# Query products by input tile in a hybrid streaming-encoder block

## The chip, the cores and the metric

The kernel runs on all 8 cores of one Trainium2 chip. Each core computes its own 256 of the 2048 frames; nothing is exchanged between cores. The metric is the device time in microseconds of the slowest core.

## What is computed

One block of a streaming encoder over 2064 frames (16 meta tokens and 2048 inputs) of width 1024. Everything is in float32.

```python
z = rmsnorm(h, norm1_g[l]) @ w_in[l]
q = z[..., :o_k]; k = z[..., o_k:o_v]; v = z[..., o_v:o_f]
f_logit = z[..., o_f:o_p] + b_f[l]
u = z[..., o_p:]
a = forgetting_attention(q, k, v, f_logit)          # 8 heads of 64
p = multiscale_pool(u, w_pool[l], pool_scale[l])    # windows 2, 4, 8, 16
h = h + jnp.concatenate([a, p], axis=-1) @ w_out[l]
up = causal_dwconv(rmsnorm(h, norm2_g[l]) @ w_up[l], conv_w[l], conv_b[l])
h = h + (jax.nn.silu(gate) * val) @ w_down[l]
y = rmsnorm(h, normf_g)
```

`rmsnorm` is a product with a gain per channel and a division by the root mean square over the channels. The kernel multiplies by the gain first, runs the matrix product, and scales the product by the factor afterwards.

## The kernel before

Every float32 operand of a large product is split into a high half (`_hi`, written by ScalarE as a rounding copy) and a low half (`_lo`, what is left, a subtraction on VectorE, for some weights on GpSimd). A product is then three matmuls: high by high, high by low, low by high (`PASSES`, L61).

The work of the first 60 us, with which the change deals:

- **Queries.** `project` (L1448) makes unit u. Units 0 to 3 are the four query tiles of 128 columns; each runs over the 8 channel tiles `KT` of the core's own 292 columns `xo` (260 of them used), so 24 matmuls a unit, into banks 0 to 3. A unit's weights are one 512 KB load `w_q[m]` that holds one group of 128 output columns for all 8 channel tiles. The first two (`HALVED`) come as two halves of 256 KB.
- **Pooling products.** Units 4 to 7 (`w_u`, 24 matmuls each on 292 columns) use banks 4, 5, 0 and 1.
- **Values.** `values(b)` (L1478) runs over blocks of frame tiles. Block 0 has three tiles and two column halves e, so six value units of 24 matmuls. All units with e = 0 come first. Units with e = 0 need the value weights v0 and v1, and units with e = 1 need v2 and v3. Later blocks have four units each.
- **Statistics.** ScalarE squares an input (`squares`), VectorE adds the squares (`add_squares`), TensorE sums them over the partitions (`stats`, L1465), VectorE makes the mean (L1034), ScalarE the root (`roots`, L729), and VectorE the reciprocal (L1036). Part 0 is the core's own columns, part 1 is value block 0, and so on.
- **Queues.** All loads are issued by SyncE in one written order (L514 to L552). A load into a buffer that was used before waits for the low half of what was in it. ScalarE, VectorE and GpSimd each run a list written out by hand (L803 to L846, L1144 to L1188, L574 onwards), strictly in that order. GpSimd has nothing to do between 2.3 us and 48.9 us.
- **Warm-up.** `WARM` = 19 matmuls on a tile of ones (L1651) run from 1.12 us, before any input has landed.

The value units of block 0 wait so (L1482 to L1488):

```python
                    if t == 0:
                        for i in (2 * e, 2 * e + 1):
                            pe.wait_ge(*lo_sem(AT["v", i]))
                    if v >= 4:
                        pe.wait_ge(v_out, v - 3)
                    else:
                        pe.wait_ge(proj_out, v + 3)
```

After these come seven more value blocks, the keys, attention with eight heads, the output product and the MLP.

Of the kernel before, what the change touches and what calls it, by code (L numbers as in the profile page):

```python
# [118 lines left out]
def lo_on_vector(i):  # L119

    return i < STAGED or i >= LATE

# [68 lines left out]
EARLY_ITEMS = 5  # L191
HALVED = 2
WARM = 19

# [34 lines left out]
def encoder_block(nc, i_, out):  # L229
    with ExitStack() as ctx:  # L230
# [3 lines left out]
        def sem(name):  # L234
            return ctx.enter_context(nc.semaphore(name))
# [100 lines left out]
        first_landed = [sem(f"first_landed{x}") for x in range(2 * HALVED)]  # L336
        first_hi, first_lo = sem("first_hi"), sem("first_lo")
        xo_landed, x_landed = ([sem(f"{n}{half}") for half in range(2)] for n in ("xo_landed", "x_landed"))
        xk_landed = [sem(f"xk_landed{s}") for s in range(KEY_RAW)]
# [90 lines left out]
        def used(i):  # L430

            kind, n = STREAM[i]
            return {"q": (proj_done, Q_UNIT + n + 1), "u": (proj_done, U_UNIT + n + 1), "pool": (map_done, GROUPS),
                    "out": (out_done, n + 1), "gate": (up_done, 2 * n + 1), "value": (up_done, 2 * n + 2),
                    "down": (dn_done, n + 1)}[kind]
# [27 lines left out]
        def _(sp):  # L463
# [14 lines left out]

            def load_own(half):
                k0, k1 = HALVES[half]  # L480
                sp.dma_start(xo_raw[:, k0:k1, :], i_["xq"][:, k0:k1, :]).then_inc(xo_landed[half], 16)

# [78 lines left out]
        def _(pool):  # L561
# [12 lines left out]
            for t, value in ((ident, 0.0), (mask, 0.0), (tri, 1.0)):  # L574
# [92 lines left out]
        def _(act):  # L667
# [24 lines left out]
            def landed(part, half):  # L692
                act.wait_ge(xo_landed[half] if part == 0 else x_landed[half], 16 * max(1, part))

# [109 lines left out]
            x_hi(0, 0)  # L804
            first_split_hi(0, 0)
            x_hi(0, 1)
            first_split_hi(0, 1)
            for half in range(2):
                first_split_hi(1, half)
            act.wait_ge(small_landed, 16)  # L810
            split_hi(AT["q", 2])
            squares(0, 0)
            squares(0, 1)
            split_hi(AT["q", 3])
            split_hi(AT["u", 0])
            split_hi(AT["u", 1])
            roots(0)
            x_hi(1, 0)
            x_hi(1, 1)
            split_hi(AT["u", 2])  # L820
            squares(1, 0)
            squares(1, 1)
            split_hi(AT["u", 3])
            split_hi(AT["v", 0])
            split_hi(AT["v", 1])
            roots(1)
# [168 lines left out]
        def _(dve):  # L995
# [16 lines left out]
            def key_x_lo(x):  # L1012
# [4 lines left out]
                                               ALU.mult, ALU.subtract).then_inc(xklo_done, 1)  # L1017

            def add_squares(part):
# [9 lines left out]
            def factors(part):  # L1029
# [4 lines left out]
                nc.vector.tensor_scalar(factor, stat_ps[:, 0:n], 1.0 / D, EPS, ALU.mult, ALU.add).then_inc(mean_done, 1)  # L1034
                dve.wait_ge(root_done, part + 1)
                nc.vector.reciprocal(factor, factor).then_inc(rstd_done, 1)  # L1036
# [107 lines left out]
            dve.wait_ge(gains_landed, 16)  # L1144
            x_lo(0, 0)
            first_split_lo(0, 0)
            x_lo(0, 1)
            first_split_lo(0, 1)
            for half in range(2):
                first_split_lo(1, half)  # L1150
            dve.wait_ge(small_landed, 16)
            split_lo(AT["q", 2])
            add_squares(0)
            split_lo(AT["q", 3])
            split_lo(AT["u", 0])
            split_lo(AT["u", 1])
            factors(0)
            queries_out(0)
            x_lo(1, 0)
            queries_out(1)  # L1160
            x_lo(1, 1)
            queries_out(2)
            split_lo(AT["u", 2])
            queries_out(3)
            split_lo(AT["u", 3])
            add_squares(1)
            pools_out(0)
            split_lo(AT["v", 0])
            split_lo(AT["v", 1])
            pools_out(1)  # L1170
            factors(1)
            dve.wait_ge(consts, 6)
# [6 lines left out]
            for b in range(BLOCKS):  # L1179
                if b:  # L1180
                    factors(b + 1)
# [256 lines left out]
        def _(pe):  # L1438
            def split_products(dst, w, w0, moving, ks, first=True, last=True):
# [6 lines left out]
                return mm  # L1446

            def project(u, i, c0):  # L1448

                w, w0 = weights(i)  # L1450
                if i >= HALVED:
                    pe.wait_ge(*lo_sem(i))
                if u >= 6:

                    pe.wait_ge(proj_out, u - 5)
                for k in range(KT):
                    if u < HALVED and k in (HALVES[0][0], HALVES[1][0]):
                        pe.wait_ge(first_lo, 2 * u + 1 + k // HALVES[1][0])
                    if u == 0:
                        pe.wait_ge(xlo_done, k + 1)  # L1460
# [200 lines left out]
            stats(1)  # L1661
            for b in range(BLOCKS):
# [101 lines left out]
def host(inputs):  # L1764
# [10 lines left out]
    def channel_tiles(w):  # L1775
# [6 lines left out]
    shared = {  # L1782
        "w_k": channel_tiles(w_in[:, AW:2 * AW]), "w_q": channel_tiles(w_in[:, 0:AW]),
        "w_u": channel_tiles(w_in[:, o_p:]),
# [58 lines left out]
```

## Time and profile before

| | |
|---|---|
| median of 3 runs | 563.69 us |
| lowest, highest | 563.49, 593.14 us |
| the profiled execution | 559.18 us |
| its slowest core's span (core 2) | 557.5 us |
| spans of cores 0 to 7 | 554.4, 557.1, 557.5, 556.8, 555.8, 555.9, 553.8, 556.5 us |
| mean granted clock of cores 0 to 7 | 0.995, 0.992, 0.991, 0.995, 0.997, 0.995, 0.995, 0.993 |
| busy share of TensorE, VectorE, ScalarE, GpSimd (core 2) | 97%, 72%, 56%, 14% |

A span runs from the first to the last instruction of one core. The profiled execution took 559.18 us, 1.7 us more than its longest span; the runs without a profile had their median 4.5 us higher. Times in the trace are from the start of a core's span. A granted clock of 1.00 is 2.4 GHz, 0.50 is 1.2 GHz. "Releaser" is what a waiting instruction waited for last. Loads are issued in one place and land later; a "landing" is the time from issue until the data is there.

### The profile page before, as it was taken

The numbers are of one execution on the slowest core, as the hardware profiler recorded it, in microseconds if no ns is written. First come the engines' busy times: TensorE is split into PE (matmuls) and PEld (weight loads), VectorE is DVE, ScalarE is ACT, GpSimd is POOL, SyncE is SP. The second block draws the span as 40 slices with busy tenths as digits, with TensorE's granted clock in tenths as the row PEclk, the third lists the DMA queues.
The fourth block names the chain that finished last, engine by engine and source line by source line (L and its number), as shares of the span: only waits on it lengthen the run. The fifth ranks groups of instructions, "written<-read, shape, count | busy, mean of one in ns | idle before, by whom it ended". The sixth has DMA issues, their size and how long they took to land.

```text
span 557.5 us, 10269 instructions; the slowest of 8 cores (553.8 to 557.5 us)
## 1 busy us (share of the span) xinstructions
PE 543.3 (97%) x3874; PEld 520.1 (93%) x3874; DVE 403.6 (72%) x752; ACT 309.5 (56%) x608; POOL 80.1 (14%) x62
## 2 busy tenths in 40 slices
PE   6999999999999999999999999999999999999994
PEld 5999999999999999999999989999999999999993
DVE  3788577886376545466667765979899988898862
ACT  5656567773765231077878766663345434434434
POOL 1000000001794001054555320000000000000000
PEclk9899999999999999999999999999999999999998
DMA  8962245452353430311322174737577765655402
GB/s 227 322 196 58 81 127 108 121 138 48 75 139 94 122 73 9 87 40 40 83 71 43 36 189 127 216 119 216 170 213 194 208 184 180 185 188 186 155 1 75
DMA packets 28528, 71.66 MB, mean 129 GB/s; under 512 B 2752, under 2 KB 15168, under 8 KB 27840
## 3 DMA queue, kind: packets, MB, share of 16 engines
q1 hardware_dynamic: 28480, 71.01, 45.5%
q8 instruction: 31, 0.51, 0.4%
q14 instruction: 17, 0.14, 0.1%
HBM read 65.72 MB, written 1.05 MB: 120 GB/s over the span
## 4 chain that ended last, share of the span: by engine, by line
PE 95%; DMA 2%; DVE 1%; ACT 1%; SPq 0%; issue 0%; DVEq 0%; ACTq 0%
PE bank L1443 47%; PE bank L1493 18%; PE bank L1734 10%; PE bank L1616 8%; PE bank L1607 3%; PE bank L1560 3%; PE bank L1606 3%; DMA xo_raw<-in_xq 2%; PE bank L1577 1%; PE bank L1475 1%; PE bank L1544 1%; PE bank L1746 1%; PE bank L1570 1%; PE bank L1590 0%; DVE xo_lo L1008 0%; ACT h L971 0%
## 5 line engine op out<-in xcount | busy, mean ns | idle before, releaser
L1493 PE MATMUL bank<-WV_hi,xT_hi 128*128 128x260 f32 x272 | 78.4, 288 | 0.0
L1493 PE MATMUL bank<-WV_hi,xT_lo 128*128 128x260 f32 x272 | 76.9, 283 | 0.0
L1493 PE MATMUL bank<-WV_lo,xT_hi 128*128 128x260 f32 x272 | 76.7, 282 | 0.0
L772 ACT ACTIVATE prob<-bank,gate 128x260 f32<-128x260 f32 (+3 forms) x136 | 55.2, 423 | 37.3 <-PE bank L1607 16.3
L1616 PE MATMUL bank<-prob,V 128*65 128x260 f32 (+3 forms) x272 | 68.0, 333 | 0.0
L1443 PE MATMUL bank<-xk_hi,WK_hi 128*128 128x416 f32 (+1 forms) x160 | 56.6, 354 | 0.0
L1443 PE MATMUL bank<-xk_lo,WK_hi 128*128 128x416 f32 (+1 forms) x160 | 55.6, 347 | 0.0
L1443 PE MATMUL bank<-xk_hi,WK_lo 128*128 128x416 f32 (+1 forms) x160 | 55.5, 347 | 0.0
L1493 PEld LDWEIGHTS bank<-WV_hi,xT_hi 128*128 128x128 f32 x272 | 51.2, 188 | 0.2
L1493 PEld LDWEIGHTS bank<-WV_lo,xT_hi 128*128 128x128 f32 x272 | 51.1, 188 | 0.2
L1493 PEld LDWEIGHTS bank<-WV_hi,xT_lo 128*128 128x128 f32 x272 | 51.2, 188 | 0.0
L1606 PE MATMUL bank<-Q,K 128*128 128x260 f32 (+3 forms) x136 | 46.4, 342 | 0.0
L1560 PE MATMUL bank<-Q,K 128*128 128x260 f32 (+3 forms) x136 | 44.9, 335 | 0.0
L727 ACT ACTIVATE xk_hi<-raw,small 128x416 fp32r<-128x416 f32 (+1 forms) x40 | 24.9, 639 | 34.4 <-PE bank L1443 21.4
L1343 DVE SCALAR_TENSOR_TENSOR cv<-up,small,cv 128x256 f32<-128x256 f32 x84 | 40.6, 485 | 2.9
L1016 DVE SCALAR_TENSOR_TENSOR xk_lo<-raw,small,xk_hi 128x416 fp32r<-128x416 f32 (+1 forms) x40 | 27.5, 714 | 19.5 <-ACT xk_hi L727 19.4
L1443 PE MATMUL bank<-xg_hi,slot_a_hi 128*128 128x260 f32 x136 | 38.8, 285 | 0.0
L1443 PE MATMUL bank<-xg_lo,slot_a_hi 128*128 128x260 f32 x136 | 38.5, 283 | 0.0
L1443 PE MATMUL bank<-xg_hi,slot_a_lo 128*128 128x260 f32 x136 | 38.3, 281 | 0.0
L1607 PE MATMUL bank<-Q,K 128*128 128x260 f32 (+3 forms) x136 | 37.9, 279 | 0.0
L960 ACT ACTIVATE hid_hi<-cv 128x256 fp32r<-128x256 f32 x21 | 8.8, 418 | 50.7 <-DVE cv L1354 50.7
L604 POOL TENSOR_TENSOR K<-K 64x2064 fp32r<-64x2064 f32 x7 | 32.3, 4617 | 31.0 <-ACT K L763 30.9
(248 smaller groups left out, 1627.4 us busy)
## 6 DMA issues: line engine op xcount, KB each, us to landing
raw_late<-in_w_gate SPq DMA_DIRECT2D x21, 512.0 KB, 4.6
raw_late<-in_w_value SPq DMA_DIRECT2D x21, 512.0 KB, 4.7
raw_late<-in_w_down SPq DMA_DIRECT2D x21, 512.0 KB, 4.5
x_raw<-in_xb SPq DMA_DIRECT2D x14, 512.0 KB, 5.4
raw<-in_xk SPq DMA_DIRECT2D x32, 208.0 KB, 3.4
K<-K SPq DMA_DIRECT2D x8, 516.0 KB, 4.2
raw_late<-in_w_out SPq DMA_DIRECT2D x5, 512.0 KB, 5.9
raw_first<-in_w_u SPq DMA_DIRECT2D x4, 512.0 KB, 13.8
```

The lines of the kernel that those rows point to most:

```text
L604: nc.gpsimd.tensor_tensor(K1[h % 2][rows, :], K32[rows, h // 2, :], K2[h % 2][rows, :].bitcast(F32), ALU.subtract).then_inc(klo_done, 1)
L727: nc.scalar.activation(to.hi[:, 0:n], key_raw(x), ACT.Copy, scale=const("g1", k)).then_inc(xkhi_done, 1)
L772: nc.scalar.activation(prob[s % PROBS][:, c0:QN], score_ps[s % 3][:, c0:QN], ACT.Exp, scale=SCALE, bias=gate[:, n, h:h + 1]).then_inc(exp_ ...
L1016: nc.vector.scalar_tensor_tensor(to.lo[:, 0:n], key_raw(x), const("g1", k), to.hi[:, 0:n].bitcast(F32), ALU.mult, ALU.subtract).then_inc(x ...
L1343: nc.vector.scalar_tensor_tensor(sets(to[:, :]), sets(up[w][:, :])[:, :, tap:SET + tap], t[tap], sets(to[:, :]), ALU.mult, ALU.add).then_i ...
L1443: mm = nc.tensor.matmul(dst, w.part(a)[:, w0 + k * P:w0 + (k + 1) * P], moving(b, k), start=first and x == 0 and y == 0, stop=last and x = ...
L1493: mm = nc.tensor.matmul(v_ps[v % 4][:, 0:VH], x.part(a)[:, k, cols], WV.part(c)[:, w0:w0 + VH], start=k == 0 and y == 0, stop=k == KT - 1 ...
L1560: mm = nc.tensor.matmul(ps[:, c0:QN], K2[h % 2][:, k0:k0 + P], Q2[:, h, c0:QN], start=True, stop=True)
L1606: nc.tensor.matmul(ps[:, c0:QN], K2[h % 2][:, k0:k0 + P], Q2[:, h, c0:QN], start=True, stop=False)
L1607: mm = nc.tensor.matmul(ps[:, c0:QN], K1[h % 2][:, k0:k0 + P], Q1[:, h, c0:QN], start=False, stop=True)
L1616: nc.tensor.matmul(o_ps[h % 2][0:VD, c0:QN], V32[:, n, h, :], prob[s % PROBS][:, c0:QN], start=n == 0, stop=True, skip_group_check=True).t ...
L1734: mm = nc.tensor.matmul(y_ps[n][:, :], hid[j % 2].part(a)[:, t * SET:(t + 1) * SET], w.part(b)[:, c * HALF:(c + 1) * HALF], start=False, s ...
```

## The change

Query products now run with the channel tile outermost. For each channel tile k, all four query tiles get their three matmuls, and banks 0 to 3 are filled side by side. The weights `w_q` are laid out anew so that one 512 KB load holds two channel tiles for all 512 query columns. `xo` is loaded in four parts of two channel tiles (292 KB each), between the weight loads. Only the first weight load is still halved. All pooling weights are loaded before the second part of the constants and before the first value input. ScalarE's and VectorE's lists are rewritten to match. The low halves of u2, u3, v0 and v1 move from VectorE to GpSimd. The warm-up matmuls are gone. The query units are scaled by VectorE in one row after the factor is there. The statistics of value block 0 (`stats(1)`) move from ahead of the value units to behind the second of six. A split or load waits for `q_used`, which counts pairs of channel tiles done.

```diff
-    return i < STAGED or i >= LATE
+    return i >= LATE or i < STAGED and i not in EARLY_POOL
-HALVED = 2
-WARM = 19
+HALVED = 1
+EARLY_POOL = [AT["u", 2], AT["u", 3], AT["v", 0], AT["v", 1]]
...
             load_own(0)
             load_first(0, 0)
-            load_own(1)
             load_first(0, 1)
-            for half in range(2):
-                load_first(1, half)
+            for g in range(1, KT // 2):
+                load_own(g)
+                load_weights(AT["q", g])
+            for i in range(AT["u", 0], AT["v", 0]):
+                load_weights(i)
             sp.dma_start(small[:, gains.stop:], i_["small"][:, gains.stop:]).then_inc(small_landed, 16)
-            for i in range(HALVED, AT["u", 2]):
-                load_weights(i)
             load_x(0, 0)
             load_x(0, 1)
-            for i in range(AT["u", 2], AT["k", 0]):
+            for i in range(AT["v", 0], AT["k", 0]):
                 load_weights(i)
...
+            for i in EARLY_POOL:
+                split_lo(i)
...
+            def queries():
+
+                for k in range(KT):
+                    i = AT["q", k // 2]
+                    w, _ = weights(i)
+                    if i < HALVED:
+                        pe.wait_ge(first_lo, k + 1)
+                    else:
+                        pe.wait_ge(*lo_sem(i))
+                    pe.wait_ge(xlo_done, k + 1)
+                    for m in range(PAIRS):
+                        w0 = k % 2 * AW + m * P
+                        for y, (a, b) in enumerate(PASSES):
+                            mm = nc.tensor.matmul(sets(own_ps[Q_UNIT + m][:, 0:QN]), w.part(a)[:, w0:w0 + P],
+                                                  sets(xo.part(b)[:, k, :])[:, :, REACH:SU], start=k == 0 and y == 0,
+                                                  stop=k == KT - 1 and y == 2)
+                        if k == KT - 1:
+                            mm.then_inc(proj_done, 1)
+                    if k % 2 and k < KT - 1:
+                        mm.then_inc(q_used, 1)
...
             def values(b):
                 pe.wait_ge(xlo_done, KT * (b + 2))
                 for v in range(units_before(b), units_before(b + 1)):
+                    if v == 2:
+                        stats(1)
...
-            pe.wait_ge(ones_set, 1)
-            for _ in range(WARM):
-                nc.tensor.matmul(turn_ps[:, 0:P], ones[:, :], ones[:, :], start=True, stop=True)
             pe.wait_ge(consts, 6)
             pe.wait_ge(ones_set, 8)
-            for m in range(PAIRS):
-                project(Q_UNIT + m, AT["q", m], REACH)
-                if m == 2:
-                    stats(0)
+            queries()
+            stats(0)
             for g in range(GROUPS):
                 project(U_UNIT + g, AT["u", g], 0)
-            stats(1)
             for b in range(BLOCKS):
                 values(b)
```

Two places of the instruction order matter below. The first is VectorE around the factor of value block 0, before. `rstd` is the factor of the block's frames, `WV_lo<-raw_first0` and `raw_first1` are the low halves of v2 and v3, `u32` are the pooling units:

```order
L1026 TENSOR_TENSOR x_sq<-x_sq 128x544 [waits add_done]
L1062 TENSOR_TENSOR u32<-bank4,rstd_own 128x292 [waits proj_done]
L1000 TENSOR_TENSOR WV_lo<-raw0,WV_hi 128x1040 [waits w_hi]
L1000 TENSOR_TENSOR WV_lo<-raw1,WV_hi 128x1040 [waits w_hi]
L1062 TENSOR_TENSOR u32<-bank5,rstd_own 128x292 [waits proj_done]
L1034 TENSOR_SCALAR rstd<-bank6 128x272 [waits stats_done]
L1036 RECIPROCAL rstd<-rstd 128x272 [waits root_done]
...
L1062 TENSOR_TENSOR u32<-bank0,rstd_own 128x292 [waits proj_done]
L1000 TENSOR_TENSOR WV_lo<-raw_first0,WV_hi 128x1040 [waits w_hi]
L1000 TENSOR_TENSOR WV_lo<-raw_first1,WV_hi 128x1040 [waits w_hi]
```

The same place now:

```order
L1047 TENSOR_TENSOR x_sq<-x_sq 128x544 [waits add_done]
L1087 TENSOR_TENSOR u32<-bank5,rstd_own 128x292 [waits proj_done]
L1055 TENSOR_SCALAR rstd<-bank6 128x272 [waits stats_done]
L1061 RECIPROCAL rstd<-rstd 128x272 [waits root_done]
...
L1087 TENSOR_TENSOR u32<-bank0,rstd_own 128x292 [waits proj_done]
L1014 TENSOR_TENSOR WV_lo<-raw_first0,WV_hi 128x1040 [waits w_hi]
L1014 TENSOR_TENSOR WV_lo<-raw_first1,WV_hi 128x1040 [waits w_hi]
```

The low halves of v0 and v1 have left this list. Those of v2 and v3 stand where they stood, behind the instruction that waits for the statistics of block 0. The second place is TensorE at the start of the values, before (each row is the first matmul of a value unit, or belongs to the statistics; the rest of the 24 is left out):

```order
L1475 MATMUL bank6<-x_sq,ones 128x272 [waits mean_done,add_done]
L1475 MATMUL bank6<-x_sq,ones 128x272
L1493 MATMUL bank2<-WV_hi,xT0_hi 128x260 [waits w_lo_dve,proj_out,xlo_done]
...
L1493 MATMUL bank3<-WV_hi,xT0_hi 128x260 [waits proj_out]
...
L1493 MATMUL bank4<-WV_hi,xT0_hi 128x260 [waits proj_out]
...
L1493 MATMUL bank5<-WV_hi,xT0_hi 128x260 [waits proj_out,w_lo_dve]
```

And now:

```order
L1536 MATMUL bank2<-WV_hi,xT0_hi 128x260 [waits w_lo_pool,proj_out,xlo_done]
...
L1536 MATMUL bank3<-WV_hi,xT0_hi 128x260 [waits proj_out]
...
L1516 MATMUL bank6<-x_sq,ones 128x272 [waits mean_done,add_done]
L1516 MATMUL bank6<-x_sq,ones 128x272
L1536 MATMUL bank4<-WV_hi,xT0_hi 128x260 [waits proj_out]
...
L1536 MATMUL bank5<-WV_hi,xT0_hi 128x260 [waits proj_out,w_lo_dve]
```

The statistics have moved from ahead of the first value unit to ahead of the third. The fourth unit (bank5) still waits for VectorE's low halves of v2 and v3.

## Rows read from the trace of the kernel before

**Rows 1.** The page, chain that ended last, by engine.

```profile
PE 95%; DMA 2%; DVE 1%; ACT 1%; SPq 0%; issue 0%; DVEq 0%; ACTq 0%
```

**Rows 2.** Timeline, TensorE of core 2: start us, us, what [idle before <-releaser].

```profile
1.12 6.37 PE L1652 MATMUL bank<-ones 128*128 128x128 f32 x38 [1.12 <-DVE eps L1130]
10.86 0.36 PE L1443 MATMUL bank<-xo_hi,first_hi 128*128 128x260 f32 x1 [3.37 <-DVE first_lo L1141]
...
14.79 0.59 PE L1443 MATMUL bank<-xo_hi,first_hi 128*128 128x260 f32 x1 [1.79 <-DVE first_lo L1141]
...
23.93 1.14 PE L1475 MATMUL bank<-xo_sq,ones 128*128 128x292 f32 x4
...
27.84 0.30 PE L1443 MATMUL bank<-xo_hi,first_hi 128*128 128x292 f32 x1
```

**Rows 3.** Stretches, core 2: us, busy and (count) of PE, PEld, DVE, ACT, POOL; clock.

```profile
14.50:18.50 4.00, 3.71 (x17) 3.72 (x18) 2.67 (x5) 3.78 (x6) 0.00 (x0) 0.50 0.99 310
```

**Rows 4.** Chain in order of time, core 2: start us, us, what.

```profile
14.79 9.31 PE bank L1443 x60
...
40.90 0.92 PE bank L1475 x4
41.82 17.32 PE bank L1493 x144
```

**Rows 5.** The same chain, core 6.

```profile
13.48 7.59 PE bank L1443 x60
```

**Rows 6.** Core 5: timeline of TensorE, and a stretch behind its idle time.

```profile
11.23 0.56 PE L1443 MATMUL bank<-xo_hi,first_hi 128*128 128x260 f32 x1 [4.18 <-DVE first_lo L1141]
...
11.30:14.10 2.80, 2.80 (x12) 2.57 (x12) 1.82 (x5) 2.40 (x6) 0.00 (x0) 0.50 1.03 384
```

**Rows 7.** SyncE's queue, core 2: start us, us, issues.

```profile
1.25 0.42 SPq L481 DMA_DIRECT2D xo_raw<-in_xq  x1
1.71 0.42 SPq L512 DMA_DIRECT2D raw<-in_w_q  x1
...
6.69 1.50 SPq L477 DMA_DIRECT2D raw_first<-in_w_q  x2
...
14.76 1.53 SPq L477 DMA_DIRECT2D raw<-in_w_v  x2
```

**Rows 8.** Loads issued in short stretches (1.2, 1.7, 6.6, 7.5, 14.7 us): KB, us to landing.

```profile
xo_raw<-in_xq SPq DMA_DIRECT2D x1, 584.0 KB, 6.2
...
raw<-in_w_q SPq DMA_DIRECT2D x1, 256.0 KB, 7.0
...
raw_first<-in_w_q SPq DMA_DIRECT2D x1, 512.0 KB, 8.5
...
raw_first<-in_w_q SPq DMA_DIRECT2D x1, 512.0 KB, 9.8
...
raw<-in_w_v SPq DMA_DIRECT2D x1, 520.0 KB, 14.8
```

**Rows 9.** Groups by form, 0 to 60 us: xcount | busy us, mean ns.

```profile
L1000 DVE TENSOR_TENSOR first_lo<-raw_first,first_hi 128x1024 fp32r<-128x1024 f32 x6 | 7.1, 1216 | 0.5 <-ACT first_hi L689 0.5
...
L689 ACT ACTIVATE first_hi<-raw_first 128x1024 fp32r<-128x1024 f32 x6 | 6.2, 1050 | 1.1 <-PE bank L1443 0.9 <-DMA raw_first<-in_w_q 0.2
...
L1008 DVE SCALAR_TENSOR_TENSOR xo_lo<-xo_raw,small,xo_hi 128x292 fp32r<-128x292 f32 x8 | 3.6, 519 | 7.7 <-ACT xo_hi L714 7.7
```

**Rows 10.** Timeline, VectorE of core 2.

```profile
41.86 0.44 DVE L1034 TENSOR_SCALAR rstd<-bank 128x272 f32<-128x272 f32 x1 [1.75 <-PE bank L1475]
...
46.50 2.38 DVE L1000 TENSOR_TENSOR WV_lo<-raw_first,WV_hi 128x1040 fp32r<-128x1040 f32 x2
```

**Rows 11.** GpSimd's low halves later on: duration ns min/median/max, starts, forms.

```profile
L566 POOL TENSOR_TENSOR slot_a_lo<-raw,slot_a_hi x3: 2377/2397/2416, 274.3 to 300.7; 128x1024 fp32r<-128x1024 f32 x3
```

**Rows 12.** VectorE L1016, whole span, then 153 to 172 us: ns min/median/max.

```profile
L1016 DVE SCALAR_TENSOR_TENSOR xk_lo<-raw,small,xk_hi x40: 622/651/1137, 134.8 to 215.5; 128x416 fp32r<-128x416 f32 x32, 128x400 fp32r<-128x400 f32 x8
...
L1016 DVE SCALAR_TENSOR_TENSOR xk_lo<-raw,small,xk_hi x11: 641/809/1137, 153.6 to 170.2; 128x416 fp32r<-128x416 f32 x11
```

More of the change, by code:

```diff
@@ L336, in encoder_block @@
         first_landed = [sem(f"first_landed{x}") for x in range(2 * HALVED)]
-        first_hi, first_lo = sem("first_hi"), sem("first_lo")
-        xo_landed, x_landed = ([sem(f"{n}{half}") for half in range(2)] for n in ("xo_landed", "x_landed"))
+        first_hi, first_lo, q_used = sem("first_hi"), sem("first_lo"), sem("q_used")
+        xo_landed, x_landed = ([sem(f"{n}{part}") for part in range(parts)]
+                               for n, parts in (("xo_landed", KT // 2), ("x_landed", 2)))
         xk_landed = [sem(f"xk_landed{s}") for s in range(KEY_RAW)]
@@ L432, in used @@
             kind, n = STREAM[i]
-            return {"q": (proj_done, Q_UNIT + n + 1), "u": (proj_done, U_UNIT + n + 1), "pool": (map_done, GROUPS),
+            return {"q": (q_used, n + 1) if n < KT // 2 - 1 else (proj_done, Q_UNIT + PAIRS), "u": (proj_done, U_UNIT + n + 1), "pool": (map_done, GROUPS),
                     "out": (out_done, n + 1), "gate": (up_done, 2 * n + 1), "value": (up_done, 2 * n + 2),
@@ L477, in load_weights, with load_own @@
                 sp.dma_start(raw[s][:, 0:width(i)], i_["w_" + kind][n]).then_inc(raw_landed[s], 16)
-            def load_own(half):
-                k0, k1 = HALVES[half]
-                sp.dma_start(xo_raw[:, k0:k1, :], i_["xq"][:, k0:k1, :]).then_inc(xo_landed[half], 16)
+            def load_own(g):
+                sp.dma_start(xo_raw[:, 2 * g:2 * g + 2, :], i_["xq"][:, 2 * g:2 * g + 2, :]).then_inc(xo_landed[g], 16)
             def load_x(b, half):
@@ L692, in landed, with own_hi @@
             def landed(part, half):
-                act.wait_ge(xo_landed[half] if part == 0 else x_landed[half], 16 * max(1, part))
+                if part:
+                    act.wait_ge(x_landed[half], 16 * part)
+                else:
+                    for g in (2 * half, 2 * half + 1):
+                        act.wait_ge(xo_landed[g], 16)
+            def own_hi(g):
+                act.wait_ge(xo_landed[g], 16)
+                for k in (2 * g, 2 * g + 1):
+                    nc.scalar.activation(xo.hi[:, k, :], xo_raw[:, k, :], ACT.Copy, scale=const("g1", k)) \
+                        .then_inc(xhi_done, 1)
             def squares(part, half):
@@ L803, in _ @@
             act.wait_ge(gains_landed, 16)
-            x_hi(0, 0)
+            own_hi(0)
             first_split_hi(0, 0)
-            x_hi(0, 1)
             first_split_hi(0, 1)
-            for half in range(2):
-                first_split_hi(1, half)
-            act.wait_ge(small_landed, 16)
+            own_hi(1)
+            split_hi(AT["q", 1])
+            own_hi(2)
             split_hi(AT["q", 2])
             squares(0, 0)
+            own_hi(3)
+            split_hi(AT["q", 3])
             squares(0, 1)
-            split_hi(AT["q", 3])
             split_hi(AT["u", 0])
             split_hi(AT["u", 1])
+            split_hi(AT["u", 2])
             roots(0)
+            split_hi(AT["u", 3])
+            act.wait_ge(small_landed, 16)
             x_hi(1, 0)
             x_hi(1, 1)
-            split_hi(AT["u", 2])
+            split_hi(AT["v", 0])
+            split_hi(AT["v", 1])
             squares(1, 0)
             squares(1, 1)
-            split_hi(AT["u", 3])
-            split_hi(AT["v", 0])
-            split_hi(AT["v", 1])
             roots(1)
@@ L1017, in key_x_lo, with own_lo @@
                                                ALU.mult, ALU.subtract).then_inc(xklo_done, 1)
+            def own_lo(g):
+                for k in (2 * g, 2 * g + 1):
+                    dve.wait_ge(xhi_done, k + 1)
+                    nc.vector.scalar_tensor_tensor(xo.lo[:, k, :], xo_raw[:, k, :], const("g1", k),
+                                                   xo.hi[:, k, :].bitcast(F32), ALU.mult, ALU.subtract) \
+                        .then_inc(xlo_done, 1)
             def add_squares(part):
@@ L1027, in add_squares, with means @@
                                             ALU.add).then_inc(add_done, 1)
-            def factors(part):
+            def means(part):
                 factor = normed(part)[4]
@@ L1034, in factors @@
                 nc.vector.tensor_scalar(factor, stat_ps[:, 0:n], 1.0 / D, EPS, ALU.mult, ALU.add).then_inc(mean_done, 1)
+            def factors(part):
+                factor = normed(part)[4]
                 dve.wait_ge(root_done, part + 1)
@@ L1144, in _ @@
             dve.wait_ge(gains_landed, 16)
-            x_lo(0, 0)
+            own_lo(0)
             first_split_lo(0, 0)
-            x_lo(0, 1)
             first_split_lo(0, 1)
-            for half in range(2):
-                first_split_lo(1, half)
-            dve.wait_ge(small_landed, 16)
+            own_lo(1)
+            split_lo(AT["q", 1])
+            own_lo(2)
             split_lo(AT["q", 2])
-            add_squares(0)
+            own_lo(3)
             split_lo(AT["q", 3])
             split_lo(AT["u", 0])
+            add_squares(0)
             split_lo(AT["u", 1])
+            means(0)
             factors(0)
             queries_out(0)
+            queries_out(1)
+            queries_out(2)
+            queries_out(3)
+            dve.wait_ge(small_landed, 16)
             x_lo(1, 0)
-            queries_out(1)
             x_lo(1, 1)
[L1162 to L1165, printed above, removed]
+            pools_out(0)
             add_squares(1)
-            pools_out(0)
-            split_lo(AT["v", 0])
-            split_lo(AT["v", 1])
             pools_out(1)
+            means(1)
             factors(1)
@@ L1180, in _ @@
                 if b:
+                    means(b + 1)
                     factors(b + 1)
@@ L1446, in split_products @@
                 return mm
+            def queries():
[4 more added lines that the diff above has]
+                        pe.wait_ge(first_lo, k + 1)
+                    else:
+                        pe.wait_ge(*lo_sem(i))
[10 more added lines that the diff above has]
+                        mm.then_inc(q_used, 1)
             def project(u, i, c0):
                 w, w0 = weights(i)
-                if i >= HALVED:
-                    pe.wait_ge(*lo_sem(i))
+                pe.wait_ge(*lo_sem(i))
                 if u >= 6:
@@ L1456, in project @@
                 for k in range(KT):
[L1457 to L1460, printed above, removed]
                     mm = split_products(sets(own_ps[u % 6][:, 0:SETS * (SU - c0)]), w, w0,
@@ L1782, in host @@
     shared = {
-        "w_k": channel_tiles(w_in[:, AW:2 * AW]), "w_q": channel_tiles(w_in[:, 0:AW]),
+        "w_k": channel_tiles(w_in[:, AW:2 * AW]),
+        "w_q": w_in[:, 0:AW].reshape(KT // 2, 2, P, AW).transpose(0, 2, 1, 3).reshape(KT // 2, P, 2 * AW),
         "w_u": channel_tiles(w_in[:, o_p:]),
```

## The prediction, as it was put on record

> **What bounds the kernel now.** I read the page first. The chain that ended last is TensorE for 95% [rows 1], so only what moves TensorE counts. A change to the first 60 us reaches the end only as the time at which TensorE starts the work behind it. I take that point as the end of value block 0. Then TensorE's timeline [rows 2]: 3.37 us idle until 10.86 us behind the warm-up, 12 query matmuls, 1.79 us idle, a restart at 14.79 us, and the pooling units from 27.84 us. From 14.79 us on it hardly pauses. Then the granted clock: from 14.5 to 18.5 us it was 0.50, so 1.2 GHz [rows 3]. TensorE had been idle for most of the time between 7.5 and 14.8 us before that. Core 6 did the same 60 matmuls at 2.4 GHz in 7.59 us, core 2 in 9.31 us [rows 4, 5]. So a spell at the low level cost core 2 1.72 us. The pooling units end at 40.90 us, the statistics of block 0 take 0.92 us, and the six value units run without a pause from 41.82 us for 17.32 us, 2.89 us each [rows 4]. Value block 0 thus ends 0.92 + 17.32 = 18.24 us behind the pooling units, at 59.14 us.
>
> **The front: when the pooling units start.** I need landing times for the new order. The loads are issued far ahead and land in order, so I read a curve of KB landed in order, from issue plus landing time [rows 7, 8]: 588 KB (gains and half of xo) at 1.25 + 6.2 = 7.4 us; 844 KB at 1.71 + 7.0 = 8.7; 2823 KB (w_q2) at 6.69 + 8.5 = 15.2; 3335 KB (w_q3, issued half through the row of two at 7.45) at 17.2; 6991 KB (v0) at 14.76 + 14.8 = 29.6. On it the new order lands the first half of w_q0 (552 KB) at about 7.2 us, q1 with its xo (1612 KB) at 12.2, q2 (2416 KB) at 14.2, q3 (3220 KB) at 16.7, u3 (5268 KB) at 23.8, all of x_raw (6471 KB) at 27.8.
>
> A 512 KB weight costs ScalarE 1.05 us and then VectorE 1.22 us, one behind the other; a tile of xo 0.52 us on VectorE [rows 9]. A half of q0 costs half of this, so TensorE starts near 8.6 us instead of 10.86. The second pair of channel tiles is ready at 12.2 + 2.3 = 14.5 us. The third is ready near 16.6: ScalarE takes 1.05 us to 15.3 us, VectorE 1.22 more. The fourth is ready near 19.4, since a squaring and the last xo lie ahead of it on ScalarE (18.1 us). A pair is 24 matmuls: 2.9 us at 2.4 GHz as in a value unit, 5.2 us at the pace of core 2's slow stretch (0.217 us a matmul).
>
> The warm-up is gone, so the first 24 matmuls run at 1.2 GHz, I assume: 8.6 to 13.8 us. That costs nothing, because pair two is not there until 14.5; if that cover were gone it would be 2.3 us. With the clock up by then the queries run 14.5, 17.4, 20.3, 23.2 us. `stats(0)` then needs VectorE's sum of squares, which follows the low half of u0, at about 23.4 us. Its 0.9 us bring the pooling units to start at 24.3 us; with a late rise of the clock, 25.5. I take 24.6 against 27.84: **-3.2 us** (bounds -4.2, with no slow matmul and data 1 us sooner, and -2.3).
>
> By the Trainium skill, TensorE: Matmul & The Clock Gate, section "What's actually happening", the array starts throttled and activity lifts it, which speaks against taking the warm-up away; by that rule the 2.3 us above would be a loss wherever data did not wait. By the rows it is covered, and the sum stays.
>
> **The moved low halves.** Two of the four were in VectorE's queue ahead of work that TensorE needs. On GpSimd one costs 2.40 us instead of 1.22 [rows 9, 11]. u2 (ready for it at 23.3 us) and u3 (26 to 29) are needed at 31 and 34 us. v0 and v1 follow ScalarE's high halves at 31 and 32 us: x_raw at 27.8 plus its eight tiles, then 1.05 each. GpSimd ends near 35.9. TensorE ends the pooling units at 24.6 + 13.06 = 37.7 us (13.06 is 40.90 - 27.84). That leaves 1.8 us.
>
> Rivalry for SBUF is the unknown. VectorE's key splits, two inputs from SBUF, took 0.651 us in the median, 0.809 while GpSimd ran its pooling windows, and up to 1.137 [rows 12], longer by up to about one GpSimd instruction. GpSimd's four take 2.4 us each now and meet VectorE's low halves of x_raw and u1. If each only stretches by a quarter, the 1.8 us hold it: 0. If VectorE's x_raw tiles stand behind two whole ones, they end near 39.7 instead of 32: 2.0 us of TensorE waiting. I take +0.6, nearer to the median row than to the largest.
>
> In a sentence by itself: the Trainium skill, SBUF — State Buffer, section "SBUF: two separate sides", has an exclusive lock held for the whole instruction between GpSimd and a VectorE instruction with two SBUF inputs; by that rule the term would be 2.0, and the rise to 1.137 agrees better with it than with a share.
>
> **The new wait.** This is the term on which I rest most. VectorE's mean for block 0 waits for `stats(1)`, and v2 and v3 stand behind it in VectorE's list. Before, the statistics ran ahead of all value units: mean at 41.86, v3's low half done at 46.50 + 2.38 = 48.88 us [rows 10], 7.06 us behind the statistics' end at 41.82. Unit four started at 41.82 + 3 x 2.89 = 50.5, 1.6 us later. Nothing waited. Now the statistics run behind unit two. Unit three covers 2.89 us of the 7.06, and unit four stands still for the rest, 7.06 - 2.89 = **+4.2 us**. It doesn't depend on when the block begins, and VectorE has no other work there: it has finished its sums at about 36.5 us and idles to 44. Behind it ScalarE's copies of values are free by 53 us (unit five would start at 54), so nothing further is late.
>
> **The clock behind the wait.** TensorE is idle 4.2 us in the middle of its densest work. The nearest row is core 5: after 4.18 us idle it ran at 0.50, 12 matmuls in 2.8 us, until about 14.2 us [rows 6]. Core 2's spell cost 1.72 us. Bounds: 0 (core 6 waited for the same data at the start and did its 60 matmuls at full pace [rows 5]), and 3.0, core 2's 1.72 and core 5's 12 slow matmuls at 0.10 each in one. I take **+1.7 us**.
>
> **Sum.** -3.2 + 0.6 + 4.2 + 1.7 = +3.3 us, on the profiled 559.18 us: 562.5. The median of the runs shown lies 4.5 us above the profiled one; the edits don't touch what lies between, so I add +3.3 to 563.69: **567.0 us**. Everything behind block 0 runs as before: the second value block is fed at about 57 us and starts near 61. The loads it needs wait for squares at about 33 and 34 us and land well before 47.
>
> **Rivals.**
> (A) The forecast: the wait opens and outweighs the front, +1.5 to +5 us. Chance 0.60.
> (B) The front pays for the wait: pooling units start at 23.6 us or sooner and the clock stays up. -4.2 + 4.2 + 0 = 0, so 563.7 (562 to 565). For it: the data allows 24.3, less one for early landings, and the 1.2 GHz matmuls are under a wait. Against: `stats(0)` waits for the sum of squares. Chance 0.22.
> (C) GpSimd and VectorE block each other whole: 2.0 in place of 0.6, and the clock at its bound of 3.0, gives -3.2 + 2.0 + 4.2 + 3.0 = +6.0, 569.7 (568.5 to 572). Chance 0.13.
> (D) Slower by over 2%: the clock stays at 1.2 GHz behind the wait. Each matmul then costs 0.217 in place of 0.120 us, and +11.3 us in all needs 8 us more than the forecast, so 83 further matmuls, about 18 us at the low level: 575. Core 2's whole loss of 1.72 us is only 18 such matmuls. Chance 0.03.
> (E) Faster by over 2%, below 552.4 us: no term gives it; even without the wait the sum is -3.2 - 0 us. A shape I don't see: 0.01. The last 0.01 goes to something else that costs little.
>
> **The numbers.** 567.0 us is A's time. The range 562.5 to 571 leaves out the lower tail of B (0.07), the upper of C (0.04), D and E: 0.15 in all. Within 2% (about what a measurement can tell from no change) lie A, B, C: 0.96; slower 0.03, faster 0.01.
>
> **What would show each step.** Front: the first query matmul near 8.6 us, the pooling units from about 24.6. Clock: 0.50 at the start, over before 15 us. GpSimd's v1 done before TensorE's first value unit; a wait there points to rivalry. New wait: about 4.2 us idle on TensorE ahead of the fourth value unit, released by VectorE's WV_lo (L1014), with a wait of VectorE at L1055 for the statistics. After it a stretch at 0.50. Value block 0 ends near 62.4 us on the slowest core. I'm wrong if there is no wait at the fourth unit, or if the first value unit waits by more than 2 us.

## The result and the profile after

The changed kernel took 567.91 us in the median of 11 runs (567.43 to 569.78). The kernel before had 563.08 us in the median of 10 runs on the same chip (562.02 to 567.03). The ratio is 1.0086 [1.0072, 1.0100], with the 95% interval in brackets: slower by 0.7 to 1.0%, 4.8 us by the ratio. The profiled execution took 567.91 us. Its slowest core is core 3 with a span of 566.1 us, against 557.5 us for core 2 before. (Some executions of either kernel and of the variants have a pair of cores or more at a lower granted clock and take 2 to 13% longer; they are left out of every median and comparison here, and where that leaves few runs, the number left is given.)

The page of after, the chain that ended last by engine; it answers to [rows 1]:

```profile
PE 92%; DVE 2%; DMA 2%; ACT 1%; issue 1%; SPq 1%; ACTq 0%; DVEq 0%
```

TensorE still bounds the kernel, but 3 points of its share have gone to other engines. The waits of TensorE on core 3 in the first 80 us (waited for: us in total, times, longest) show where:

```profile
PE bank L1486 <- DVE first_lo L1166: 8.4, 1, 8.4
PE bank L1536 <- DVE WV_lo L1014: 4.3, 1, 4.3
PE bank L1516 <- DVE xo_sq L1047: 2.5, 1, 2.5
```

The first is the start. The second stands ahead of the fourth value unit. The third stands ahead of `stats(0)`; before, core 2 had nothing like it [rows 2]. The chain of core 3 in order of time (start us, us, what), which answers to [rows 4]:

```profile
21.32 1.30 DVE xo_sq L1047
...
22.64 2.80 DVE xo_sq L1047
...
25.49 1.49 PE bank L1516 x4
26.98 13.63 PE bank L1468 x96
40.60 5.76 PE bank L1536 x48
46.37 0.93 PE bank L1516 x4
...
52.04 2.31 DVE WV_lo L1014 x2
...
54.44 10.42 PE bank L1536 x72
64.87 0.43 PE bank L1516 x2
```

Value block 0 ends at 64.87 us, 5.7 us later than before. Behind it core 3 needs 566.1 - 64.87 = 501.2 us, where core 2 needed 557.5 - 59.14 = 498.4 us. VectorE's timeline on core 3 (start us, us, line, what [idle before <-releaser]), which answers to [rows 10]:

```profile
21.24 4.19 DVE L1047 TENSOR_TENSOR xo_sq<-xo_sq 128x1168 f32<-128x1168 f32 x2
...
31.36 7.75 DVE L1022 SCALAR_TENSOR_TENSOR xT_lo<-x_raw,small,xT_hi 128x272 fp32r<-128x272 f32 x8
...
47.32 0.44 DVE L1055 TENSOR_SCALAR rstd<-bank 128x272 f32<-128x272 f32 x1 [5.52 <-PE bank L1516]
...
51.96 2.38 DVE L1014 TENSOR_TENSOR WV_lo<-raw_first,WV_hi 128x1040 fp32r<-128x1040 f32 x2
```

VectorE idles 5.52 us for the statistics and only then gets to v2 and v3, whose low halves end at 54.34 us. The first two rows are longer than their work: `lows_vector` below has the same rows at 2.17 and 3.39 us. GpSimd's timeline has its low halves beside them:

```profile
22.06 2.75 POOL L566 TENSOR_TENSOR first_lo<-raw_first,first_hi 128x1024 fp32r<-128x1024 f32 x1 [19.76 <-ACT first_hi L692]
28.98 2.39 POOL L566 TENSOR_TENSOR first_lo<-raw_first,first_hi 128x1024 fp32r<-128x1024 f32 x1 [4.17 <-ACT first_hi L692]
33.27 5.12 POOL L566 TENSOR_TENSOR WV_lo<-raw,WV_hi 128x1040 fp32r<-128x1040 f32 x2 [1.90 <-ACT WV_hi L692]
```

The source line L1022 in 28 to 41 us (duration ns min/median/max) answers to [rows 12]:

```profile
L1022 DVE SCALAR_TENSOR_TENSOR xT_lo<-x_raw,small,xT_hi x8: 489/495/2679, 31.4 to 38.6; 128x272 fp32r<-128x272 f32 x8
```

Most of the eight take 0.49 us as they do alone. The longest takes 2.68 us, 2.19 us more, nearly one of GpSimd's 2.4 us.

The clock, in stretches of core 3 (us, busy and count of PE, PEld, DVE, ACT, POOL; granted clock):

```profile
20.00:30.00 10.00, 7.54 (x49) 7.01 (x49) 8.88 (x6) 4.47 (x8) 3.76 (x2) 0.81 1.01 325
...
54.00:56.00 2.00, 1.56 (x8) 1.59 (x9) 2.00 (x6) 2.00 (x5) 0.35 (x1) 0.69 0.00 0
56.00:58.00 2.00, 2.00 (x11) 2.00 (x10) 2.00 (x6) 0.78 (x4) 0.00 (x0) 0.50 0.20 59
```

Behind the 4.3 us of idle time the clock is at 0.50 until about 58 us: 1.2 GHz, as in [rows 6]. The 0.81 of the first row is new. The statistics and the first pooling units ran in it: 13.63 us for the four pooling units in place of the 40.90 - 27.84 = 13.06 of before, so 0.6 us.

### The profile page after: what moved, and what is told of

It is laid out like the page before. It is cut to its first block, busy times and chain, and to the rows that moved or that the text cites. A ratio compares the mean times of both kernels' runs of the same rounds, so it can differ in the third digit from the quotient of the medians.

```text
span 566.1 us, 10200 instructions; the slowest of 8 cores (563.0 to 566.1 us)
## 1 busy us (share of the span) xinstructions
PE 543.2 (96%) x3836; PEld 520.1 (92%) x3836; DVE 406.5 (72%) x747; ACT 310.7 (55%) x607; POOL 90.4 (16%) x66
## 4 chain that ended last, share of the span: by engine, by line
PE 92%; DVE 2%; DMA 2%; ACT 1%; issue 1%; SPq 1%; ACTq 0%; DVEq 0%
PE bank L1468 45%; PE bank L1536 17%; PE bank L1771 10%; PE bank L1659 8%; PE bank L1650 3%; PE bank L1603 3%; PE bank L1649 3%; DMA raw_first<-in_w_q 2%; PE bank L1516 1%; PE bank L1620 1%; DVE xo_sq L1047 1%; PE bank L1587 1%; PE bank L1783 1%; PE bank L1613 1%; ACT xo_sq L716 0%
```

## The experiments

The theory: the new place of `stats(1)` costs a wait of 4.3 us and a spell at 1.2 GHz, and the new front gives 3 us back, less what GpSimd's low halves cost VectorE. The rivals: GpSimd's part is nothing, or is the whole of the loss; the warm-up was worth something.

On the three other chips the kernel before took 559.71, 559.46 and 559.68 us in the median. Ratios below are to it, on the same chip. Several expectations count in us from the first chip's 567.9 and 563.5, so their times lie too high throughout; their differences are what is tested.

### The change once more, on another chip

> The changed kernel as it is, beside the experiments. If the stretches at a granted clock of 0.81 (about 15 us each at 18, 360 and 415 us in the first profile of it) belong to the change, they are here too, and the gap to before is 4.4 us. If they belong to that chip or hour, the gap comes from the start alone: lows_vector's 563.5 plus the 2 us that GpSimd cost, about 565.5 to 566 where before is 559.7.

Measured: three runs, 564.60, 565.74 and 566.27 us, ratio 1.0108 [1.0093, 1.0123]. Core 0, the slowest, has waits of 4.3 and 2.3 us, and this chain:

```profile
26.45 12.89 PE bank L1468 x96
...
53.18 11.35 PE bank L1536 x72
64.53 0.43 PE bank L1516 x2
```

Value block 0 ends 5.4 us later than before. Behind it 562.7 - 64.53 = 498.2 us are left, as before. So here the whole loss is in the first 65 us. No stretch at 0.81 was found: core 3 has 1.00 at 20 to 30 us.

### Only the statistics moved, in the kernel before

```diff
                 for v in range(units_before(b), units_before(b + 1)):
+                    if v == 2:
+                        stats(1)
...
                 project(U_UNIT + g, AT["u", g], 0)
-            stats(1)
```

> The kernel before with one part of the change alone: the statistics of value block 0 behind the second value unit. Wait theory: 4.2 us of wait ahead of the fourth value unit and 1 to 2 us for the granted clock behind it, so 5 to 6 us above before: 569. Rival (the wait comes from the new VectorE, ScalarE and GpSimd lists together, not from this move): 563.5, no wait.

Measured: three runs, 566.05, 566.47 and 566.84 us, ratio 1.0115 [1.0097, 1.0134]. One wait is new on core 7, 4.3 us for WV_lo, and the chain shows what follows it:

```profile
25.67 15.83 PE bank L1443 x120
41.50 5.76 PE bank L1495 x48
47.26 0.93 PE bank L1475 x4
...
52.94 2.31 DVE WV_lo L1000 x2
...
55.34 11.39 PE bank L1495 x72
```

This one edit costs as much as the whole change: 6.4 us by the ratio (5.4 to 7.5), against 5 to 6 expected. The wait is 4.3 us. The 72 matmuls behind it take 11.39 us, and half of [rows 4]'s 17.32, 8.66 us, without it: the clock costs 2.7 us more. Together that is 7.0 us in this execution, which took 566.84 us, 7.1 above the median of before.

### The statistics back ahead of the values

```diff
-                    if v == 2:
-                        stats(1)
...
                 project(U_UNIT + g, AT["u", g], 0)
+            stats(1)
```

> The changed kernel with the statistics of value block 0 back ahead of the six value units; all else as changed. Wait theory (VectorE's mean stands ahead of the low halves of v2 and v3, so the fourth value unit waits): the 4.3 us wait ahead of the fourth unit is gone, and with it the stretch at 0.50 behind it; instead the statistics themselves wait about 0.8 us for the sum of squares, which ended at 41.4 us on core 3 where the pooling units ended at 40.6. Net 5 us less than the changed kernel's 567.9: about 563. Rival (the loss comes from the front, from GpSimd's low halves or from stretches at a granted clock of 0.81): stays within 1.5 us of 567.9.

Measured: 561.89 us in 5 runs, ratio 1.0034 [1.0021, 1.0046]. The wait at the fourth unit is gone, but core 6, the slowest, waits 3.5 us for x_sq ahead of `stats(1)`, where 0.8 was expected. Its chain:

```profile
30.70 7.67 DVE xT_lo L1022 x8
...
38.74 1.21 DVE x_sq L1047
...
40.76 1.93 PE bank L1516 x4
42.69 18.16 PE bank L1534 x144
```

`stats(1)` is back where its inputs aren't ready: VectorE is late with x_raw's low halves, beside GpSimd, and adds the squares behind them. The four matmuls of the statistics take 1.93 us where they took 0.92, and 40 to 50 us has a mean clock of 0.83.

### v2 and v3 ahead of the mean

```diff
-            roots(1)
             split_hi(AT["v", 2])
             split_hi(AT["v", 3])
+            roots(1)
...
             pools_out(1)
+            split_lo(AT["v", 2])
+            split_lo(AT["v", 3])
             means(1)
```

The two rows leave their old place behind `pools_out(2)`; GpSimd's row of ones, written over those weights' buffer, also waits for GpSimd's own last low half.

> The changed kernel with the statistics left behind the second value unit, but ScalarE's high halves of v2 and v3 ahead of its root, and VectorE's low halves of v2 and v3 ahead of its mean for block 0. Wait theory: no wait at the fourth unit although the statistics stay late, no wait for the sum of squares either, so about 6 us less than 567.9: 562. Rival (the place of the statistics among the value units costs by itself): the fourth unit still waits, 567 or more.

Measured: 559.50 to 561.24 us in 7 runs, ratio 1.0011 [1.0001, 1.0021]; against the change's 1.0108 that is 5.4 us less. The statistics stay behind unit two, and nothing waits at unit four. So it isn't where TensorE does the statistics that costs, but what stands behind VectorE's wait for them. The chain of core 7 has a smaller wait at the fifth unit, for ScalarE's first copy of values:

```profile
54.37 0.36 ACT V L756
...
54.93 6.04 PE bank L1537 x48
```

TensorE's wait is 0.9 us. My prediction had called unit five free; it was so only while unit four was held up.

The low halves are still on GpSimd here, and `stats(0)` waits 2.9 us on this core for the sum of squares. Behind this wait too the clock falls (a stretch of 28 to 30 us, then the pooling units in the chain):

```profile
28.00:30.00 2.00, 2.00 (x10) 2.00 (x9) 1.63 (x1) 2.00 (x4) 0.64 (x1) 0.50 0.93 316
...
27.36 14.28 PE bank L1469 x96
```

The pooling units take 14.28 us in place of 13.06. Behind 2.3 us of the same wait in `after_again` they took 12.89, so such a wait doesn't always bring a slow spell.

### The four low halves back on VectorE

```diff
-EARLY_POOL = [AT["u", 2], AT["u", 3], AT["v", 0], AT["v", 1]]
+EARLY_POOL = []
...
             queries_out(3)
+            split_lo(AT["u", 2])
+            split_lo(AT["u", 3])
...
             pools_out(0)
+            split_lo(AT["v", 0])
+            split_lo(AT["v", 1])
             add_squares(1)
```

> The changed kernel with the low halves of u2, u3, v0 and v1 back on VectorE, u2 and u3 behind the queries, v0 and v1 behind the first pooling unit; GpSimd has none. Lock theory (GpSimd's 2.4 us instruction holds up VectorE instructions with two inputs from SBUF): VectorE's sum of squares of part 0 takes 2.2 us again instead of 4.2, the x_raw low halves 3.5 instead of 7.8, TensorE's wait of 2.5 us ahead of the first statistics shrinks to 0.5, and the time falls by about 2 us to 566; the 4.3 us wait at the fourth unit stays. Rival (VectorE is slower in this stretch for another reason, such as the loads): the sum of squares stays at 4 us and the time at 567.9 or above, since VectorE has 4.9 us more to do.

Measured: 563.50 us in 4 runs, ratio 1.0067 [1.0053, 1.0081]; against 1.0108 for the change itself that is 2.3 us less, 1.1 to 3.4 with both intervals. The two profiled executions lie 1.4 us apart. VectorE's timeline on core 1, and below it TensorE's chain:

```profile
21.39 2.17 DVE L1047 TENSOR_TENSOR xo_sq<-xo_sq 128x1168 f32<-128x1168 f32 x2
...
31.51 3.39 DVE L1022 SCALAR_TENSOR_TENSOR xT_lo<-x_raw,small,xT_hi 128x272 fp32r<-128x272 f32 x8
```

```profile
24.86 12.88 PE bank L1472 x96
...
51.90 11.41 PE bank L1540 x72
```

The sum of squares takes 2.17 us in place of 4.19, x_raw's eight tiles 3.39 in place of 7.75. VectorE does v0 and v1 itself and has them at 37.6 us, sooner than GpSimd's 38.39. The pooling units start at 24.86 us. The wait of 4.3 us stays, and so does the slow spell.

### The four low halves on GpSimd, in the kernel before

```diff
-    return i < STAGED or i >= LATE
+    return i >= LATE or i < STAGED and i not in EARLY_POOL
...
+            for i in EARLY_POOL:
+                split_lo(i)
```

VectorE's four rows for u2, u3, v0 and v1 go.

> The kernel before with one part of the change alone: the low halves of u2, u3, v0 and v1 on GpSimd. Lock theory: a VectorE instruction with two SBUF inputs (x_raw's low halves from 30.4 us, the squares from 35 us) waits out a whole GpSimd instruction of 2.4 us once or twice, so these groups take 2 to 5 us longer; but VectorE is rid of 4.9 us and TensorE has slack of 2 us or more at each of these, so the time stays within 1 us of before, 559.5 to 560.5. Rival (the move itself costs TensorE time wherever it is made): 561.5 or more, with a wait ahead of the statistics or of a value unit.

Measured: 563.80 us in 5 runs, ratio 1.0083 [1.0069, 1.0096]. I had expected it hidden; the rival was right. On core 7 (VectorE's timeline, then TensorE's chain):

```profile
31.10 8.26 DVE L1013 SCALAR_TENSOR_TENSOR xT_lo<-x_raw,small,xT_hi 128x272 fp32r<-128x272 f32 x4
...
39.95 3.59 DVE L1031 TENSOR_TENSOR x_sq<-x_sq 128x1088 f32<-128x1088 f32 x2
```

```profile
43.60 2.18 PE bank L1476 x4
45.78 17.90 PE bank L1494 x144
```

Four instructions of 0.49 us took 8.26 us, since GpSimd's four run from 31.07 to 41.64 us with 0.5 us between two of them. VectorE was relieved of four instructions of 1.2 us and ended later. TensorE waits 2.0 us for x_sq and then runs below full pace: 43 to 50 us has a mean clock of 0.76.

### The warm-up taken away, and put back

`WARM = 19` became 0 in the kernel before, and its three lines went back into the changed kernel.

> The kernel before without its warm-up matmuls. The 12 first matmuls at 1.2 GHz lie under the wait to 14.8 us. Behind it every core now starts low, as the slowest core did already: the slowest core's time rises by 0 to 1 us, 559.5 to 560.5, and the cores draw together. Rival (the warm-up is worth its spell on the slowest core too): 561.5 or more.

> The changed kernel with the 19 warm-up matmuls back. Cover theory: the first 24 query matmuls run at 2.4 GHz and TensorE then waits for the second pair of weights instead, so nothing is gained: after_again's time, 566 within 1 us. Rival (taking the warm-up away cost its 2.3 us): 564 or less.

Measured: without the warm-up, the kernel before takes 559.87 us in 11 runs, ratio 1.0005 [0.9996, 1.0013], so -0.2 to +0.7 us. On core 2 the 60 query matmuls begin at 14.82 us and take 10.16 us where [rows 4] has 9.31. The changed kernel with warm-up has three runs, 564.06, 564.53 and 568.46 us, ratio 1.0111 [1.0081, 1.0141], against 1.0108 without; three scattered runs leave 1.9 us open either way, and two of them lie below the 565 to 567 that I expected. So in the kernel before, the warm-up is worth under a microsecond; in the changed one no gain was measured. With it, TensorE on core 5 idles 2.3 us between warm-up and first query matmul, runs 24 query matmuls fast and waits 1.0 us for the second pair's weights:

```profile
PE bank L1487 <- DVE first_lo L1167: 2.3, 1, 2.3
PE bank L1537 <- DVE xT_lo L1023: 1.1, 1, 1.1
PE bank L1487 <- DVE first_lo L1015: 1.0, 1, 1.0
```

The second row is the wait at the first value unit that the prediction placed: 1.1 us here.

### All repairs together

`v23_lows` joins the edits of `v23_first` and `lows_vector`. `best1` also moves the statistics from behind the second unit to behind the first. `best2` has `add_squares(0)` ahead of u0's low half on top, and `best1_warm` is `best1` with the warm-up.

```diff
-                    if v == 2:
+                    if v == 1:
                         stats(1)
```

> The changed kernel with both edits: high and low halves of v2 and v3 ahead of block 0's root and mean, and all low halves on VectorE. Wait and lock theories add up: lows_vector's 563.5 less its 4.3 us wait and 1.2 us for the clock behind it, plus about 1.2 us because the fifth value unit must wait for ScalarE's first copy of values (it did in v23_first): about 559.2, level with before or 1 us under. Rival (they don't add: VectorE's 4.9 us more makes the value weights late): 561 or more, with a wait ahead of the first value unit.

> As v23_lows, and the statistics of block 0 one unit earlier, behind the first value unit instead of the second. The mean and ScalarE's first copy come 2.9 us earlier, so no value unit waits: TensorE without a pause from the pooling units on, about 1.2 us less than v23_lows, 558. Rival (the wait at the fifth unit was not due to the place of the statistics): same as v23_lows.

> As best1, and VectorE adds the squares of part 0 ahead of the low half of u0. The sum is ready at about 21.5 us instead of 23.5, so the first statistics start when the queries end (22.3 us): about 1 us less than best1, 557. Rival (the low half of u0, then at 22.7 us, becomes what TensorE waits for, or the queries themselves end no earlier than 23.5): same as best1.

> best1 (halves of v2 and v3 ahead of block 0's root and mean, all low halves on VectorE, statistics behind the first value unit) with the 19 warm-up matmuls as well. Cover theory: no gain over best1's 556.8 from the warm-up, within 0.7 us. Rival (the start at 1.2 GHz costs something once nothing else waits): 555 or less.

Measured: no run of `v23_lows` is left of seven (572.20 to 573.64 us, each with two to six cores at a mean granted clock near 0.944), so it has no time to compare. The six other cores of its profiled execution have spans of 554.8 to 555.6 us. `best1` has two runs left of six, 556.85 and 556.76 us, `best2` one of six, 556.50 us: too few for an interval. `best1_warm` has five of six: 556.84 us, ratio 0.9951 [0.9939, 0.9963], level with `best1`, which has no warm-up. It beats both kernels; it is 2.7 us faster than the one before. Its core 3:

```profile
25.48 12.89 PE bank L1473 x96
38.45 3.12 PE bank L1541 x24
41.57 0.92 PE bank L1521 x4
42.49 14.43 PE bank L1541 x120
```

TensorE doesn't stop from the pooling units on, and block 0 ends at 56.92 us, 2.2 us sooner than in [rows 4]. This is what the new front is worth once nothing takes it back.

## Why the prediction was right or wrong

The time (567.91 for 567.0) and the sign came out, but not by the sum. The term for the new wait was right, and the one for the clock behind it right in kind. The term for GpSimd's rivalry was too small by a factor of about four (2.3 us, as a difference of two ratios), and put in the wrong place.

| step | forecast | after, core 3 | the same kernel on another chip, core 0 |
|---|---|---|---|
| pooling units start | 24.6 us | 26.98 | 26.45 |
| against 27.84 of before | -3.2 | -0.9 | -1.4 |
| pooling units' length against 13.06 | 0 | +0.6 | -0.2 |
| wait ahead of the first value unit | +0.6 | 0 | 0 |
| wait ahead of the fourth | +4.2 | +4.3 | +4.3 |
| clock behind it (72 matmuls against 8.66 us) | +1.7 | +1.8 | +2.7 |
| end of value block 0, against 59.14 us | +3.3 | +5.7 | +5.4 |
| behind it | 0 | +2.8 | -0.2 |

**The front.** Right in its working. The first query matmul came at 8.39 us (forecast 8.6), and 24 of them ran 0.217 us apart until 13.72 us, when the second pair began (forecast 14.5). That is the pace of [rows 3], at 1.2 GHz; yet the profile's granted clock reads 1.00 in 8 to 14 us of core 3, where I had said 0.50. With the low halves on VectorE the pooling units start at 24.86 us (forecast 24.6), 3.0 us sooner than before. That the warm-up's gain lay under a wait, as forecast, is what the runs with and without it allow, in the changed kernel only to within 1.9 us.

**Rivalry.** This is the step that failed: "I take +0.6, nearer to the median row than to the largest". [rows 12] had the largest in it, 1.137 against 0.651 us, and I read the median, which is made mostly of instructions that met none of GpSimd's. What counts is what happens on a meeting: VectorE stands still for what is left of the GpSimd instruction. My other branch, in which x_raw's tiles stand behind two whole instructions and end near 39.7 us, is the one that came: they ended at 31.36 + 7.75 = 39.11 us on core 3. `lows_vector` against the change puts the price at 2.3 us, and `b_pool` puts it at 4.6 us (0.83%) in the kernel before. I had also looked only at x_raw's tiles and the first value unit; there it cost 0.7 and 0.6 us, on cores 5 and 6, and nothing on core 3, whose pooling units ended at 40.60 us for 37.7. The worse meeting was u2's low half on GpSimd at 22.06 us with VectorE's sum of squares at 22.64 us, for which `stats(0)` waits: 1.7 to 2.8 us on cores 0, 3, 4 and 7. My line on u2, "ready for it at 23.3 us", and the one on the squares, "23.4 us", stand two paragraphs apart. Side by side they leave the two 0.1 us from clearing each other; u2 was ready 1.2 us sooner. On core 2, where GpSimd began at 22.36 us, as late as the second of the two additions, that addition took its 0.78 us, and u1's low half behind it 3.39 us instead.

By the Trainium skill, SBUF — State Buffer, section "Who interferes with whom", a VectorE instruction with two SBUF inputs and a GpSimd instruction that reads SBUF hold each other off whole, and the one that starts first wins. The trace agrees: 489 ns alone, 2679 ns at most. The prediction quoted the rule and did not follow it.

**The new wait.** Right, in place and size: 4.3 us for 4.2, ended by WV_lo, with VectorE's wait of 5.52 us for the statistics in front. `b_stats_late` makes it out of nothing, `v23_first` takes it away without moving the statistics.

**The clock.** Right in kind, at the low end in size. 1.7 was one core's spell; the 72 matmuls take 10.24 to 11.36 us on the cores of after, so 1.6 to 2.7 us. On the slowest cores of the four other runs with this wait they take 11.35 to 11.66 us, so 2.7 to 3.0; other cores of these runs have as little as 10.22 us.

**"Nothing further late".** It held for the change, and would not have held without the fourth unit's wait (0.9 us at the fifth in `v23_first`).

**The sum and the rivals.** Rival C, to which I gave 0.13, describes the mechanism better than the forecast: GpSimd and VectorE block each other whole (2.0 forecast, 2.3 measured) and the clock costs near its bound (3.0 forecast, 2.7 measured). Its +6.0 is what the other chip shows (1.0108, 6.0 us). On the first chip the loss was 4.8 us, between A's +3.3 and C's +6.0. That 567.0 lay so near is partly luck: +3.3 was forecast and +4.8 measured, and the base of 563.69 lay 0.6 us above the median of before. B failed on both of its conditions: the pooling units started later than 23.6 us, even with the low halves on VectorE (24.86), and the clock did not stay up.

**Behind block 0.** Core 3's +2.8 us there come with stretches at a granted clock of 0.81, which the same kernel didn't have on another chip. The core's column adds up to +8.5 us, not to the +4.8 measured, since it compares two profiled executions, 567.91 and 559.18 us. The kernel before was slower on the first chip too, 563.08 us against 559.5 to 559.7 elsewhere, and its profiled execution, 559.18 us, lies 2.8 us below the fastest of its runs there, so it can't show why. My step "the edits don't touch what lies between" failed with it: after's profiled execution lies at its median, not 4.5 us below. So what 0.81 costs each of the two kernels, and why the ratio is smaller there, stays open.

## What to carry to other kernels

When an instruction that waits for TensorE's result is put later, look at what stands behind it in the same engine's list: here the price was two weight splits, and moving those two rows, with ScalarE's copies for them, repaired it. Work handed to an idle GpSimd isn't free beside a VectorE that reads two SBUF inputs; count each GpSimd instruction whole against the VectorE work it can meet, and put those times side by side. Price a wait of four microseconds on TensorE with the slow spell behind it, here another 1.6 to 3.0 us.

## What was unexpected of the hardware

**A third granted clock.** In the profiled execution of after the cores show 0.81 in spells, core 3 for example in 18 to 33 us. The row of core 3 for 20 to 30 us stands above; a later one is this:

```profile
362.00:372.00 10.00, 10.00 (x77) 10.00 (x76) 7.47 (x15) 7.11 (x12) 0.00 (x0) 0.81 0.85 250
```

The same stretch of the same kernel on another chip had 85 matmuls in place of 77, at 1.00:

```profile
362.00:372.00 10.00, 10.00 (x85) 10.00 (x84) 8.25 (x18) 7.65 (x15) 0.00 (x0) 1.00 0.73 206
```

All 11 runs of after on the first chip have mean clocks of 0.971 to 0.988. By the Trainium skill, TensorE: Matmul & The Clock Gate, section "Seeing it yourself", a limiter takes a die to 13/16 of the clock when three of its cores run dense matmuls, and holds it while the load lasts. The level agrees, 13/16 being 0.8125. The holding doesn't: these spells end after some 15 us while TensorE stays busy, and on the other chips every core in the profiles compared above has a mean clock of 0.985 or more.

**Relief that makes an engine later.** Relieving VectorE of four instructions of 1.2 us made it finish later (`b_pool`), because four of 2.4 us on GpSimd held up work that had stood behind them.
